# Down product of a mixture of experts: seven block products in place of eight for two token tiles

### What is the reference?

```python
def expert_choice(xn, w_router, w_gate, w_up, w_down):
    xt = xn.reshape(-1, shp[-1])
    t = xt.shape[0]
    cap = EC_CAPACITY_FACTOR * t // N_EXPERTS
    aff = jax.nn.softmax((xt @ w_router).astype(jnp.float32), axis=-1)
    g, idx = lax.top_k(aff.T, cap)
    xe = xt[idx]
    hdn = jax.nn.silu(jnp.einsum('ecd,edf->ecf', xe, w_gate)) * jnp.einsum('ecd,edf->ecf', xe, w_up)
    ye = jnp.einsum('ecf,efd->ecd', hdn, w_down)
    ye = ye * g[..., None].astype(ye.dtype)
    y = jnp.zeros_like(xt).at[idx.reshape(-1)].add(ye.reshape(-1, shp[-1]))
```

### What does the change do?

For experts 1 to 13 the down product of the first two token tiles is done by Strassen's scheme (in a form with seven products): the tokens (two tiles), the hidden columns (two halves) and the output columns (two halves) form two-by-two blocks. The weight blocks are B11, B12, B21, B22, and four differences of them are further units: T3 = B12 - B11, T1 = B22 - B12, T2 = B22 - T3, T4 = B21 - T2. GpSimd forms each in place in a staging buffer, and it is split like a loaded unit, so that an expert has sixteen units. On the token side ScalarE and VectorE form the sums X, Y and Z of `hid`, split them, and write them into the parts of `hT_hi` and `hT_lo` whose first content is no longer needed. Seven products go to banks for the two tiles, and VectorE adds them into the output rows one after another. The third tile keeps its four ordinary block products. B11 is multiplied already between the last two pairs of gate and up. The ring of split units has four places for these experts. Experts 0, 14 and 15 are done as before.

In short form (`...` for what is left out):

```diff
     RS, RW = 4, 3
+    CLASSIC = [(w, j) for j in range(NU) for w in ("w_gate", "w_up")] + [("w_down", j) for j in range(NU)]
+    SEVEN = [("w_gate", 0), ("w_up", 0), ("w_gate", 1), ("w_up", 1), ("w_gate", 2), ("B11", 0), ("w_up", 2), ("w_gate", 3), ("w_up", 3), ("B12", 2),
+             ("T3", None), ("T1", None), ("B21", 1), ("T2", None), ("B22", 3), ("T4", None)]
+    SEVEN_LOADS = [0, 1, 2, 3, 4, 5, 6, 7, 8, 9, 14, 12]
+    SEVEN_STAGE = [0, 1, 2, 3, 0, 1, 2, 3, 0, 2, 2, 1, 0, 1, 3, 0]
+    SEVENS = range(1, NE - 2)
...
+        self.ring, self.after = [], []
+        used = [-RW + r for r in range(RW)] + [self.base[1] - RW]
+        for n, (e, _, _, _) in enumerate(self.units):
+            r = min(range(RW + 1 if self.seven(e) else RW), key=lambda r: used[r])
+            self.ring.append(r)
+            self.after.append(used[r] + 1)
+            used[r] = n
+        self.done = {u: [n for n in range(len(self.units)) if self.after[n] == u] for u in range(len(self.units))}
...
+                    def form(out, a, b):
+                        nc.gpsimd.tensor_tensor(out, a, b, ALU.subtract).then_inc(weights.t_set, 1)
+
+                    arrived("B11")
+                    arrived("B12")
+                    made("B11")
+                    form(ring("B11"), ring("B12"), ring("B11"))
+                    arrived("B22")
+                    made("B12")
+                    pool.wait_ge(weights.t_set, k + 1)
+                    form(ring("B12"), ring("B22"), ring("B12"))
+                    made("T1")
+                    form(ring("B11"), ring("B22"), ring("B11"))
+                    arrived("B21")
+                    made("B21")
+                    pool.wait_ge(weights.t_set, k + 3)
+                    form(ring("B21"), ring("B21"), ring("B11"))
...
+                def splits(n):
+                    for k in plan.done[n]:
+                        ge(act, s["unit_done"], n)
...
+                    for m, (w, j) in enumerate(Plan.SEVEN):
+                        splits(b + m)
+                        if w == "w_gate":
+                            act.wait_ge(s["unit_done"], b + m + 1)
+                            ge(act, s["hid_sb"], e * NU + j)
+                            nc.scalar.activation(act_g[:], ps_g[:, :, 0:S], ACT.Silu).then_inc(s["act_sb"], 1)
...
+                        elif w == "B12":
+                            for r in (0, 1):
+                                hi_quads(e + 1, r)
+                        elif w == "T3":
+                            for r in (2, 3):
+                                hi_quads(e + 1, r)
+                        elif w == "T1":
+                            finished("T3")
+                            act.wait_ge(s["s2_set"], 2 * k + 2)
+                            nc.scalar.activation(hT_hi[:, 0:HK, P:2 * P], Y, ACT.Copy).then_inc(s["s_hi_sb"], 1)
+                            for r in (4, 5):
+                                hi_quads(e + 1, r)
+                        elif w == "B21":
+                            finished("B21")
+                            act.wait_ge(s["s4_set"], 2 * k + 2)
+                            nc.scalar.activation(hT_hi[:, HK:KC, 0:P], Z, ACT.Copy).then_inc(s["s_hi_sb"], 1)
+                            out(0, 2, third[0])
+                        elif w == "B22":
+                            finished("B22")
+                            out(1, 2, third[1]).then_inc(s["y_out"], 1)
...
+                    def low(rows, x):
+                        nc.vector.tensor_tensor(hT_lo[rows], x, hT_hi[rows].bitcast(F32), ALU.subtract).then_inc(s["s_lo_sb"], 1)
...
+                    def hidden(m, j):
+                        dve.wait_ge(s["act_sb"], e * NU + j + 1)
+                        dve.wait_ge(s["unit_done"], b + m + 1)
+                        ge(dve, s["h_lo_sb"], e * NU + j)
...
+                        nc.vector.tensor_tensor(hid[:], act_g[:], ps_u[:, :, 0:S], ALU.mult).then_inc(s["hid_sb"], 1)
+                        own = slice(2 * j, 2 * j + 2)
+                        low_of = slice(2 * j - HK, 2 * j - HK + 2)
+                        dve.wait_ge(s["hid_sb"], e * NU + j + 1)
+                        if j < 2:
+                            nc.vector.tensor_tensor(Y[:, own, :], hid[:, :, 0:P], hid[:, :, P:2 * P], ALU.subtract).then_inc(s["s3_set"], 1)
+                            dve.wait_ge(s["h_hi_sb"], e * NU + j + 1)
+                            nc.vector.tensor_tensor(outer(hT_lo[:, own, :]), outer(hid[:]), outer(hT_hi[:, own, :]).bitcast(F32),
+                                                    ALU.subtract).then_inc(s["h_lo_sb"], 1)
+                            dve.wait_ge(s["s_hi_sb"], 6 * k + j + 1)
+                            low((slice(None), own, slice(P, 2 * P)), Y[:, own, :])
+                        else:
+                            dve.wait_ge(s["x_set"], 2 * k + 2)
+                            nc.vector.tensor_tensor(X[:, low_of, :], X[:, low_of, :], hid[:, :, P:2 * P], ALU.add).then_inc(s["s1_set"], 1)
+                            nc.vector.tensor_tensor(Y[:, low_of, :], hid[:, :, P:2 * P], Y[:, low_of, :], ALU.subtract).then_inc(s["s2_set"], 1)
+                            dve.wait_ge(s["h_hi_sb"], e * NU + j + 1)
+                            nc.vector.tensor_tensor(hT_lo[:, own, :], hid[:], hT_hi[:, own, :].bitcast(F32), ALU.subtract).then_inc(s["h_lo_sb"], 1)
+                            dve.wait_ge(s["s_hi_sb"], 6 * k + j + 1)
+                            low((slice(None), low_of, slice(0, P)), X[:, low_of, :])
+                            dve.wait_ge(s["s2_set"], 2 * k + j - 1)
+                            nc.vector.tensor_tensor(Z[:, low_of, :], hid[:, :, 0:P], Y[:, low_of, :], ALU.subtract).then_inc(s["s4_set"], 1)
...
+                    def out(c, q, bank, more):
+                        return nc.vector.scalar_tensor_tensor(out=part(e, c, q), in0=bank, scalar=gates[:, u, q:q + 1], in1=more,
+                                                              op0=ALU.mult, op1=ALU.add)
+
+                    def quads(*rounds):
+                        for r in rounds:
+                            turn_quads(e + 1, r)
+                        for r in rounds:
+                            lo_quads(e + 1, r)
+
+                    def put(count):
+                        dve.wait_ge(s["seven_out"], 7 * k + count)
+
+                    for m, (w, j) in enumerate(Plan.SEVEN):
+                        for n in plan.done[b + m]:
+                            split(n)
+                        if w == "w_up":
+                            hidden(m, j)
+                        elif w == "B12":
+                            dve.wait_ge(s["s4_set"], 2 * k + 2)
+                            quads(0, 1)
+                        elif w == "T3":
+                            quads(2, 3)
+                            finished("T3")
+                            dve.wait_ge(s["p1_out"], k + 1)
+                            out(0, 1, bank_7, part(e, 1, 1)).then_inc(s["seven_out"], 1)
+                        elif w == "T1":
+                            dve.wait_ge(s["s_hi_sb"], 6 * k + 5)
+                            low((slice(None), slice(0, HK), slice(P, 2 * P)), Y)
+                            quads(4, 5)
+                        elif w == "B21":
+                            finished("B21")
+                            out(0, 0, bank_1, part(e, 1, 0)).then_inc(s["seven_out"], 1)
+                        elif w == "T2":
+                            dve.wait_ge(s["s_hi_sb"], 6 * k + 6)
+                            low((slice(None), slice(HK, KC), slice(0, P)), Z)
+                            finished("T2")
+                            put(2)
+                            out(0, 1, bank_6, part(e, 0, 1)).then_inc(s["seven_out"], 1)
+                            out(1, 0, bank_6, part(e, 1, 0)).then_inc(s["seven_out"], 1)
+                            put(3)
+                            out(1, 1, bank_5, part(e, 0, 1)).then_inc(s["seven_out"], 1)
+                            put(4)
+                            out(1, 0, bank_5, part(e, 1, 0)).then_inc(s["seven_out"], 1)
+                        elif w == "B22":
+                            finished("B22")
+                            put(6)
+                            out(1, 0, bank_7, part(e, 1, 0)).then_inc(s["seven_out"], 1)
+                        elif w == "T4":
+                            finished("T4")
+                            put(7)
+                            out(0, 1, bank_1, part(e, 0, 1)).then_inc(s["y_out"], 1)
...
+                def block_product(n, bank, q, first, start, stop):
+
+                    own = slice(q * P, (q + 1) * P)
+                    for k in range(HK):
+                        for i, (a, b) in enumerate(passes(n, hT_hi, hT_lo)):
+                            x_ = nc.tensor.matmul(bank, b[:, first + k, own], weights.down(a)[:, k, :], start=start and k == 0 and i == 0,
```

(154 more changed lines are left out.)

137 lines of the change are left out of this document (108 added, 29 removed).

### What did one profiled run look like?

The page is one execution under the profiler, slowest core; times in us unless marked ns, Lnnn a source line. Parts: engine busy times, 40 slices in busy tenths (PEclk is TensorE's granted clock), DMA queues, the critical chain, the costliest instruction groups (busy, mean ns, idle before and its releaser), DMA issues. The chain is left out here.

```text
span 3257.7 us, 52182 instructions
## 1 busy us (share of the span) xinstructions
PE 3147.5 (97%) x19180; PEld 2749.1 (84%) x19180; DVE 1686.1 (52%) x3635; ACT 1398.5 (43%) x2948; POOL 731.4 (22%) x752
## 2 busy tenths in 40 slices
PE   8999999997999999999599999999999999999997
PEld 5888888886777777888399999999999999999996
DVE  5455545544777774555654444444444344443555
ACT  5333333333888883333333333333333333333443
POOL 0111111112311542222122201222102222112332
PEclk9999999998999999999699999999999999999998
DMA  6222222224654545555257766667667677666895
GB/s 216 61 54 55 52 59 53 50 61 139 215 160 125 156 112 178 192 188 179 99 159 169 158 144 161 166 166 169 148 151 169 164 168 163 138 161 167 232 273 216
DMA packets 389232, 476.13 MB, mean 146 GB/s; under 512 B 132016, under 2 KB 268976, under 8 KB 388912
## 3 DMA queue, kind: packets, MB, share of 16 engines
q1 hardware_dynamic: 368304, 404.35, 45.9%
q0 software_dynamic: 20736, 69.22, 8.5%
HBM read 361.44 MB, written 112.00 MB: 145 GB/s over the span
## 5 line engine op out<-in xcount | busy, mean ns | idle before, releaser
L2212 DVE TENSOR_TENSOR exp_lo<-exp_stage,exp_hi 128x2048 fp32r<-128x2048 f32 x192 | 440.1, 2293 | 563.8 <-ACT exp_hi L1775 563.8
L1775 ACT ACTIVATE exp_hi<-exp_stage 128x2048 fp32r<-128x2048 f32 x192 | 366.5, 1909 | 8.8 <-PE exp_ps_t L2513 4.3
L2489 PE MATMUL exp_ps_g<-exp_xT_hi,exp_lo 128*128 128x384 f32 x1024 | 344.0, 336 | 6.0 <-DVE exp_lo L2212 4.8
L2489 PE MATMUL exp_ps_g<-exp_xT_hi,exp_hi 128*128 128x384 f32 x1024 | 343.6, 336 | 0.0
L2489 PE MATMUL exp_ps_g<-exp_xT_lo,exp_hi 128*128 128x384 f32 x1024 | 343.5, 335 | 0.0
L2489 PE MATMUL exp_ps_u<-exp_xT_hi,exp_lo 128*128 128x384 f32 x1024 | 342.6, 335 | 0.0
L2489 PE MATMUL exp_ps_u<-exp_xT_hi,exp_hi 128*128 128x384 f32 x1024 | 342.3, 334 | 0.0
L2489 PE MATMUL exp_ps_u<-exp_xT_lo,exp_hi 128*128 128x384 f32 x1024 | 342.3, 334 | 0.0
L2019 POOL DMA_INDIRECT scratch_y<-exp_area,route_slots x45 | 91.4, 2030 | 937.0 <-issue 900.8
L1307 ACT ACTIVATE att_prob<-att_prob,att_o 128x256 f32<-128x256 f32 (+1 forms) x576 | 265.7, 465 | 67.0 <-DVE att_o L1356 66.7
L1971 POOL DMA_INDIRECT exp_xe<-scratch_xn,exp_rows_of x180 | 214.4, 1191 | 103.8 <-issue 54.5
(11 more groups left out here) (354 smaller groups left out, 7209.3 us busy)
## 6 DMA issues: line engine op xcount, KB each, us to landing
exp_stage<-in_w_gate SPq DMA_DIRECT2D x256, 256.0 KB, 5.3
exp_stage<-in_w_up SPq DMA_DIRECT2D x256, 256.0 KB, 5.3
exp_stage<-in_w_down SPq DMA_DIRECT2D x256, 256.0 KB, 3.9
out_qT<-scratch_o SPq DMA_DIRECT2D x72, 264.0 KB, 3.0
first_v<-scratch_v SPq DMA_DIRECT2D x64, 256.0 KB, 3.9
scratch_xn<-mix_xn SPq DMA_DIRECT2D x24, 544.0 KB, 3.5
memory_x<-in_x SPq DMA_DIRECT2D x24, 512.0 KB, 3.3
first_v<-scratch_v SPq DMA_DIRECT2D x192, 64.0 KB, 2.1
```

Source lines behind the costliest of these rows:

```text
L1775: self.nc.scalar.activation(self.hi[:, m % self.RW, :, :], self.stage[:, m % self.RS, :, :], ACT.Copy).then_inc(self.hi_sb, 1)
L2212: nc.vector.tensor_tensor(w_lo[:, m % RW, :, :], stage[:, m % RS, :, :], w_hi[:, m % RW, :, :].bitcast(F32), ALU.subtract).then_inc(s["w_l ...
L2489: x_ = nc.tensor.matmul(ps[:, f, 0:S], a[:, m % RW, k, f * P:(f + 1) * P], b[:, k, :], start=(n == 0), stop=(n == 3 * KC - 1))
```

### How long did it take before?

| | |
|---|---|
| Time, median of 3 runs | 3259.62 us (3259.16 to 3260.09) |
| The profiled execution | 3259.46 us, span 3257.7 us, mean granted clock 0.981 |
| TensorE matmul busy | 3147.5 us (97%) |
| TensorE weight loads | 2749.1 us (84%) |
| VectorE busy | 1686.1 us (52%) |
| ScalarE busy | 1398.5 us (43%) |
| GpSimd busy | 731.4 us (22%) |
| Split of the weights: ScalarE copies, VectorE remainders | 192 of 1909 ns, 192 of 2293 ns |

### What was expected?

TensorE was taken to bound the expert phase. Waits of 11.7 us minus 2.7 us of saved matmuls lose 9 us per expert, 117 us over 13 experts, giving 3376 us, between 3325 and 3425.

### Did it help?

Change in run time: +4.0%.

The changed kernel takes 3387.56 us (median of four runs, 3382.98 to 3400.45) against 3259.86 us before: 127.7 us more, a ratio of 1.040 with a 95% interval of 1.0384 to 1.0417. The forecast was 3376 us, slower, between 3325 and 3425.

The account below looks back on a forecast made before the run.

Parts of the forecast that it names:

- TensorE sets the time: Expert phase: TensorE is busy all 20.00 us of a 20 us down-product stretch, VectorE has 11.77 us of work.
- the matmuls saved are worth 35 us: Down products: twelve matmuls fewer per expert at 0.227 us each, 2.7 us less, over 13 experts 35 us.
- The preparation no longer hides behind the matmuls: Behind the last up product: a 6.42 us chain turn hid behind 8.2 us of matmuls; now a unit is often 2.7.
- T2's second operand: Remainder that T2's product awaits: ready 20.3 us after the last up product, with TensorE there at 13.6.
- that of B22's second half: Operand for B22's second half: ready about 30.8 us after the last up product, with TensorE ready at 25.8.
- The sum of the waits: TensorE's two idle times in the down products of each changed expert: 6.7 and 5.0 us, together 11.7 us.
- that ahead of T2's product: Down products: TensorE idles 6.7 us per expert before T2's product, until VectorE's remainder is ready.
- that ahead of B22's second half: Down products: TensorE idles 5.0 us more per expert, behind two more splits, an output and a remainder.
- the clock: TensorE in the expert phase: granted clock read as 1.00 before the change; no slow-clock term in the forecast.
- GpSimd: GpSimd's weight differences: said to have ten us of slack and given no cost; no row prices them.

Follow-up runs that it names:

- run 71: Not a run label: the words are "in each single run 71 to 92 us of waits", where 71 to 92 us is a range of waits.

### Why was the prediction right?

**The main cause, with its number.** In the changed kernel TensorE waits 117.0 us for two remainders that VectorE makes: 98.0 us ahead of the product with T2 (7.5 us in each of 13 experts) and 19.0 us ahead of the second half of B22. VectorE and ScalarE prepare weights, token sums and the next expert's tokens in one fixed order, and in the stretch behind the last up product this takes about 31 us where TensorE has 24.5 us of matmuls. With that preparation thinned out and put in time (GpSimd's differences and the next expert's token turning made small, two remainders and that turning moved ahead) the same matmuls ran in 3237.6 us, 19.7 us faster than the kernel before.

**TensorE sets the time, and the matmuls saved are worth 35 us.** Right in kind: 156 matmuls are gone, at 0.227 us each. In that run, with nothing late, 26 us of it showed in TensorE's busy time. The nine missing are only partly explained: some 4 by matmuls that follow each other at 0.233 us when their weights stand in the added place of the ring, and 2.3 by a difference ahead of the expert phase.

**The preparation no longer hides behind the matmuls.** This was the step that carried the forecast, and it held. A cycle of split, transposes and remainders takes 6.4 us before, and a weight unit now often gives TensorE only 2.7 us of work. T2's second operand was forecast ready 20.3 us behind the last up product and came at 21.2; that of B22's second half at 30.8 and came at 30.7. That the first comes within a microsecond is in part luck: 21.2 contains a hold by GpSimd that the forecast put at nothing. With GpSimd's differences made small the operand came at 19.1, as a cycle took 6.0 us there, so VectorE's own work was put 1.2 us too long and the hold made up for it.

**The sum of the waits.** The wait ahead of T2's product was forecast at 6.7 us and was 7.5; that ahead of B22's second half at 5.0 and was 1.5 on the mean (0.8 to 2.3). 152 us of waits were forecast and 117 measured. The second was mis-sized because TensorE came to it later, by the longer first wait and by a slow clock that the forecast did not have.

**What was left out: the clock.** Behind the pause ahead of T2's product TensorE's granted clock is 0.50 in every expert, and T2's twelve matmuls took 4.29 us instead of 2.73 in the expert that was read; in five of the thirteen experts it falls to 0.50 once more behind the second pause. TensorE's busy time is 34.3 us above that of the run with nothing late, which has the same matmuls (3155.7 against 3121.4). So the account is 117 us of waits + 34 us of slow clock - 26 us of saved matmuls = 125 us, beside 123.5 us between the profiled executions (3382.98 and 3259.46 us) and 127.7 between the medians. The forecast was 152 us of waits - 35 us of saved matmuls = 117 us (3376 us; 3387.56 were measured). That it came so near is luck in the sizes: the waits were put 35 us too long and the slow clock, 34 us, was left out. The direction of the change and the way of the loss were forecast rightly.

**What was taken for nothing: GpSimd.** It was said to have slack, and it does deliver in time; but while it forms a difference of two operands (4.65 us) a subtraction on VectorE with two operands in SBUF stands still, 3.98 us instead of 0.69. With GpSimd's differences cut to 32 elements the kernel was 104.8 us over the one before instead of 127.7: 22.9 us.

**Order or amount?** Both. With only the two remainders moved ahead, and the computation full, the loss fell to 104.8 us, and a wait of 37.4 us for B22's split appeared in place of most of T2's. With the turning of the next expert's tokens made small in its old place it fell to 78.1 us. The single gains (22.9, 22.9 and 49.6 us) add up to 95 us and together, with the small turning rounds also placed earlier, they are 147: in each single run 71 to 92 us of waits for VectorE's preparation were left. What the earlier place of the rounds alone is worth, and whether the full work could be placed so that the change pays, was not tried.

### What carries over to other kernels?

When a change takes work from the engine that sets the time, look at the stretch where it is taken: write down, in program order, what the other engines must finish there, with durations from the trace, and compare it with what the bound engine has left. An engine that is busy 52% of the span before (VectorE) can be the bound in such a stretch. A pause of TensorE can cost more than its length, since the matmuls behind it may run at half clock (34 us beside 117 us of waits here); and "an idle engine does it" is not free where that engine and a busy one read SBUF with two operands each.

### What did the runs show of the hardware?

- A VectorE subtraction of two SBUF operands that met a GpSimd one took 3.98 us instead of 0.69 and ended 0.55 us behind it; transposes in the same stretch kept their 0.70 and 0.67 us, and a multiplication with one operand in PSUM its 0.95 us. The longest split of 2.29 us lasted 5.25 us in the changed kernel.
- GpSimd's difference of two 128x2048 f32 operands takes 4.65 us, a VectorE subtraction of the same shape 2.29 us.
- In one expert of the kernel with the remainders moved ahead, a pause of 1.54 us left the granted clock at 1.00, and one of 2.88 us that followed 12 matmuls later brought it to 0.50 (in 11 of its 13 experts; in two the clock fell only behind the next pause, of 3.60 us). In the changed kernel one of 2.22 us did so too, 24 matmuls behind a pause of 7.53 us, while second pauses of 0.8 to 1.2 us left it at 1.00. At 0.50, 128x512 matmuls start every 0.43 us instead of every 0.227.
- 512-column matmuls whose weights stand in the added fourth place of the ring start every 0.233 us instead of 0.227; 384-column ones every 0.173 us wherever the weights stand. No run here shows why.
